# A residual add by accumulating transfers at the output of the first layer

### Which function is being tuned?

```python
y = jnp.concatenate([y_a, y_b], axis=-1) * jax.nn.silu(z)
x = x + gate * (y @ w_out)                    # end of layer 0, context tokens likewise
...
h = rms_norm(x, norm_g) * (1 + scale) + shift # start of layer 1
```

### What does the change do?

VectorE only scales the product by the gate, into one of four buffers instead of two (the two x buffers join the ring). GpSimd then issues a transfer that adds x from memory into that buffer. The store and the square wait for this transfer instead of VectorE's add. The modulation is two tiles behind instead of one, and writes its intermediate to a pair of buffers of its own. ScalarE copies the transposed tile to HT ahead of the square instead of after it. The weights of the next stage (`wload`) are still issued by GpSimd at t == 16, now between the accumulating transfers of tiles 16 and 17.

```diff
-    LXN = [AR.alloc([D], F32), AR.alloc([D], F32)]
+    LXN = [AR.alloc([D], F32), AR.alloc([D], F32)] + XT
-    XB = [XT[0], XT[1], AR.alloc([D], F32), AR.alloc([D], F32)]
+    MT = [AR.alloc([D], F32), AR.alloc([D], F32)]
 def sp_out0:
-        load(0) ... load(17)          # x and ctx tiles into XB
         for t in range(NTL):
-            sp.wait_ge(lo_x, 2 * (t + 1))
-            sp.dma_start(out=xs1[t * 128:(t + 1) * 128, :], in_=LXN[t % 2]).then_inc(d_st[t % 2], 16)
+            sp.wait_ge(d_pl[t % 4], added(t))
+            sp.dma_start(out=xs1[t * 128:(t + 1) * 128, :], in_=LXN[t % 4]).then_inc(d_st[t % 4], 16)
     def pool_out0(pool):
         for t in range(NT):
+            pool.wait_ge(lo_t, 2 * (t + 1))
+            pool.dma_start(out=LXN[t % 4], in_=xsrc(0, t), accum_op=ALU.add).then_inc(d_pl[t % 4], 16)
             if t == 16:
                 pool.wait_ge(lz_pe, 40)
                 wload(pool, W0, d_fz, w_in_d[1], 2048, 512, 512)
                 wload(pool, W0, d_w0, w_in_d[1], 1536, 512)
-            pool_rstd(pool, NT + t, t)
+            if t >= 1:
+                pool_rstd(pool, NT + t - 1, t - 1)
+        pool_rstd(pool, NT + 17, 17)
 def act_out0:
+                if t >= 3:
+                    act_ht(act, NT + t - 3, t - 3)
                 if t >= 1:
                     square1(t - 1)            # waits d_pl[t % 4] instead of lo_x
-                if t >= 3:
-                    act_ht(act, NT + t - 3, t - 3)
 def dve_out0:
-        def residual(t):
-            dve.wait_ge(d_x[t % 4], xt_at['out0', t])
-            if t >= 2: ...
+        def gated(t):
+            if t >= 4:
+                dve.wait_ge(nm_t, NT + t - 3)
+                dve.wait_ge(nm_sq, NT + t - 3)
+                dve.wait_ge(d_st[t % 4], 16 * (t // 4))
             for half in range(2):
                 dve.wait_ge(lo_pe, u + 1)
-                dve.tensor_tensor(LXN[t % 2][:, sl], bank(4 + u % 3), GATE[:, wsel(t), sl], op=ALU.mult).then_inc(lo_t, 1)
-                dve.wait_ge(lo_t, u + 1)
-                dve.tensor_tensor(LXN[t % 2][:, sl], LXN[t % 2][:, sl], XB[t % 4][:, sl], op=ALU.add).then_inc(lo_x, 1)
+                dve.tensor_tensor(LXN[t % 4][:, sl], bank(4 + u % 3), GATE[:, wsel(t), sl], op=ALU.mult).then_inc(lo_t, 1)
         def modulate1(t):                     # XB[t % 4] becomes MT[t % 2]
+            if t >= 2:
+                dve.wait_ge(nm_hb, NT + t - 1)
 ...
                 if t >= 0:
-                    residual(t)
+                    gated(t)
+                if t >= 2:
+                    modulate1(t - 2)
-                if t >= 1:
-                    modulate1(t - 1)
 ...
         for t in (16, 17):
-            residual(t)
-            modulate1(t - 1)
+            gated(t)
+            modulate1(t - 2)
+        modulate1(16)
         modulate1(17)
```

More of the change, by code:

```diff
@@ L252, in build @@
     d_st = [sem(f"store{i}") for i in range(4)]
-    d_ss = [sem(f"shift_scale{i}_landed") for i in range(4)]
+    d_pl = [sem(f"pool_slot{i}_landed") for i in range(4)]
     d_rw, d_ar, d_cg = sem("rows32_landed"), sem("ada_slot_landed"), sem("conv_gate_weights_landed")
@@ L265, in xslot @@
             return t % 4
-        return t % 4 if ph == 'out0' else t % 3
-    for ph, n in (('norm0', NT), ('out0', NT), ('out1', NTL)):
+        return t % 3
+    for ph, n in (('norm0', NT), ('out1', NTL)):
         for t in range(n):
@@ L345, in pool_setup @@
         for i in range(4):
-            pool.dma_start(out=SLOT[i], in_=w_ada_d[0].rearrange("(k q) n -> q k n", q=128)[:, :, i * 512:(i + 1) * 512]).then_inc(d_ss[i], 16)
+            pool.dma_start(out=SLOT[i], in_=w_ada_d[0].rearrange("(k q) n -> q k n", q=128)[:, :, i * 512:(i + 1) * 512]).then_inc(d_pl[i], 16)
         wload(pool, W0, d_cg, w_in_d[0], 512, 512, 512)
@@ L376, in pe_setup @@
             if w == 0:
-                pe.wait_ge(d_ss[blk], 16)
+                pe.wait_ge(d_pl[blk], 16)
             for k in range(KC):
@@ L861, in build @@
                                                     sem("ln_out"), sem("attn_gated"))
-    lo_pe, lo_t, lo_x, d_bc = sem("l0_out_projected"), sem("l0_out_gated"), sem("l0_out_xn"), sem("ada_broadcast")
+    lo_pe, lo_t, d_bc = sem("l0_out_projected"), sem("l0_out_gated"), sem("ada_broadcast")
     AR.off = 0
-    LXN = [AR.alloc([D], F32), AR.alloc([D], F32)]
+    LXN = [AR.alloc([D], F32), AR.alloc([D], F32)] + XT
     LSZ = [AR.alloc([512], F32), AR.alloc([512], F32)]
-    XB = [XT[0], XT[1], AR.alloc([D], F32), AR.alloc([D], F32)]
+    MT = [AR.alloc([D], F32), AR.alloc([D], F32)]
     HB1c = AR.alloc([D], BF16)
@@ L893, in sp_out0, with added @@
             sp.dma_start(out=GATE[:, w, :], in_=ada_rows[w, 0:1024].partition_broadcast(128)).then_inc(d_bc, 16)
[L894 to L903, removed]
-        for t in range(NTL):
-            sp.wait_ge(lo_x, 2 * (t + 1))
-            sp.dma_start(out=xs1[t * 128:(t + 1) * 128, :], in_=LXN[t % 2]).then_inc(d_st[t % 2], 16)
[L907 to L911, removed]
+        for t in range(NTL):
+            sp.wait_ge(d_pl[t % 4], added(t))
+            sp.dma_start(out=xs1[t * 128:(t + 1) * 128, :], in_=LXN[t % 4]).then_inc(d_st[t % 4], 16)
+        for i in range(4):
+            sp.wait_ge(d_st[i], 16 * 4)
+    def added(t):
+        return 16 + 16 * (t // 4 + 1)
     def pool_out0(pool):
         for t in range(NT):
+            pool.wait_ge(lo_t, 2 * (t + 1))
+            pool.dma_start(out=LXN[t % 4], in_=xsrc(0, t), accum_op=ALU.add).then_inc(d_pl[t % 4], 16)
             if t == 16:
@@ L1032, in square1 @@
         def square1(t):
-            act.wait_ge(lo_x, 2 * (t + 1))
+            act.wait_ge(d_pl[t % 4], added(t))
             act.wait_ge(nm_sq, NT + t)
-            act.activation(NJUNK[:], LXN[t % 2], AF.Square, accum_out=SS[:, t:t + 1]).then_inc(nm_sq, 1)
+            act.activation(NJUNK[:], LXN[t % 4], AF.Square, accum_out=SS[:, t:t + 1]).then_inc(nm_sq, 1)
         act.wait_ge(cv_out, 20)
@@ L1098, in residual @@
                 dve.wait_ge(lo_pe, u + 1)
-                dve.tensor_tensor(LXN[t % 2][:, sl], bank(4 + u % 3), GATE[:, wsel(t), sl], op=ALU.mult).then_inc(lo_t, 1)
-                dve.wait_ge(lo_t, u + 1)
-                dve.tensor_tensor(LXN[t % 2][:, sl], LXN[t % 2][:, sl], XB[t % 4][:, sl], op=ALU.add).then_inc(lo_x, 1)
+                dve.tensor_tensor(LXN[t % 4][:, sl], bank(4 + u % 3), GATE[:, wsel(t), sl], op=ALU.mult).then_inc(lo_t, 1)
         def modulate1(t):
             dve.wait_ge(nm_rs, NT + t + 1)
-            dve.wait_ge(lo_x, 2 * t + 2)
-            dve.scalar_tensor_tensor(XB[t % 4], LXN[t % 2], RS[:, t:t + 1], A1[:, wsel(t), :], op0=ALU.mult, op1=ALU.mult).then_inc(nm_t, 1)
+            if t >= 2:
+                dve.wait_ge(nm_hb, NT + t - 1)
+            dve.scalar_tensor_tensor(MT[t % 2], LXN[t % 4], RS[:, t:t + 1], A1[:, wsel(t), :], op0=ALU.mult, op1=ALU.mult).then_inc(nm_t, 1)
             dve.wait_ge(nm_t, NT + t + 1)
@@ L1109, in modulate1 @@
                 dve.wait_ge(nm_tr, NT + t - 2)
-            dve.tensor_tensor(HB1[t % 3], XB[t % 4], S1[:, wsel(t), :], op=ALU.add).then_inc(nm_hb, 1)
+            dve.tensor_tensor(HB1[t % 3], MT[t % 2], S1[:, wsel(t), :], op=ALU.add).then_inc(nm_hb, 1)
         dve.wait_ge(at_y, len(UNITS))
@@ L1169, in st_before @@
     def st_before(t, i):
-        return 16 * ((8 if i < 2 else 0) + len([u for u in range(t) if u % 4 == i]))
+        return 16 * (4 + len([u for u in range(t) if u % 4 == i]))
     def pool_out1(pool):
```

### Where does the old version spend its time?

One profiled execution on the slowest core, in us unless ns is written; L12 is line 12 of the kernel. 1 busy time (PEld: TensorE's weight loads), 2 busy tenths in 40 slices (PEclk: granted clock), 3 DMA queues, 4 the chain that ended last, 5 costly groups with the idle time before them and its releaser, 6 DMA issues.

```text
span 1204.7 us, 19029 instructions; the slowest of 8 cores (1194.9 to 1204.7 us)
## 1 busy us (share of the span) xinstructions
PE 1007.2 (84%) x6260; PEld 409.2 (34%) x6260; DVE 655.0 (54%) x877; ACT 697.0 (58%) x909; POOL 90.9 (8%) x139
## 2 busy tenths in 40 slices
PE   5668878878998998988898986799899999985963
PEld 1234434422332332322343443344343333322421
DVE  0538666644233323241578887543314876867676
ACT  2336753578897998979765653222136676754211
POOL 4111110000000000000011112000100100000001
PEclk9879998889999999999999989799999999988997
DMA  9993462580111110505013336520520403110555
GB/s 177 168 243 58 94 105 37 81 160 19 37 46 37 38 45 12 106 2 141 35 54 110 116 125 152 128 27 1 79 27 1 54 1 63 14 23 1 192 197 188
DMA packets 58331, 96.11 MB, mean 80 GB/s; under 512 B 17399, under 2 KB 39383, under 8 KB 57853
## 3 DMA queue, kind: packets, MB, share of 16 engines
q0 software_dynamic: 37648, 32.18, 20.1%
q1 hardware_dynamic: 20590, 62.72, 16.7%
HBM read 100.53 MB, written 16.81 MB: 97 GB/s over the span
## 4 chain that ended last, share of the span: by engine, by line
PE 51%; DVE 16%; issue 12%; DMA 10%; ACT 8%; POOL 1%; DVEq 1%; another core or an unknown queue 1%; SPq 0%; ACTq 0%; POOLq 0%
PE PS L769 6%; PE PS L1533 6%; PE PS L780 5%; PE PS L785 4%; ACT ARENA L828 4%; DMA YT<-w_ada 4%; PE PS L801 3%; PE PS L947 3%; PE PS L1512 3%; PE PS L1293 2%; PE PS L1285 2%; PE PS L1565 2%; PE PS L1545 2%; PE PS L592 2%; DMA YT<-x 1%
## 5 line engine op out<-in xcount | busy, mean ns | idle before, releaser
L828 ACT ACTIVATE ARENA<-PS 128x1024 bf16<-128x1024 f32 (+1 forms) x296 | 279.8, 1013 | 43.4 <-PE PS L769 42.0
L1623 ACT ACTIVATE ARENA<-PS 128x1024 bf16<-128x1024 f32 (+1 forms) x112 | 108.0, 995 | 54.6 <-PE PS L1545 54.5
L769 PE MATMUL PS<-ARENA 64*128 64x512 bf16 (+1 forms) x592 | 116.5, 391 | 18.3 <-ACT ARENA L828 9.6
L780 PE MATMUL PS<-ARENA 128*64 128x512 bf16 (+1 forms) x592 | 118.3, 396 | 9.4 <-DVE YT L842 9.2
L785 PE MATMUL PS<-ARENA 128*64 128x512 bf16 (+1 forms) x592 | 115.2, 385 | 5.9 <-DVE ARENA L838 5.5
L1533 PE MATMUL PS<-HT,W 128*128 128x512 bf16 (+1 forms) x416 | 96.0, 377 | 0.2 <-ACT ARENA L1601 0.2
L848 DVE TENSOR_SCALAR YT<-PS,VT 128x512 bf16<-128x512 f32 (+1 forms) x20 | 13.9, 697 | 143.8 <-PE PS L801 143.8
L947 PE MATMUL PS<-HT,W 128*128 128x512 bf16 (+1 forms) x320 | 68.9, 370 | 10.2 <-ACT ARENA L1030 6.5
L1186 PE MATMUL PS<-W,YT 128*128 128x512 bf16 x256 | 60.5, 396 | 19.5 <-DVE ARENA L1208 13.0
L769 PEld LDWEIGHTS PS<-ARENA 64*128 64x128 bf16 x592 | 30.4, 93 | 128.6 <-issue 128.6
L964 PE MATMUL PS<-ARENA,YT 128*128 128x512 bf16 x288 | 69.7, 397 | 3.7 <-DVE ARENA L1099 2.1
(11 more groups left out here) (220 smaller groups left out, 1603.0 us busy)
## 6 DMA issues: line engine op xcount, KB each, us to landing
YT<-w_ada POOLq DMA_DIRECT2D x12, 1024.0 KB, 14.2
XTB<-x SPq DMA_DIRECT2D x16, 512.0 KB, 7.7
xs<-ARENA SPq DMA_DIRECT2D x16, 512.0 KB, 2.9
out<-ARENA SPq DMA_DIRECT2D x16, 512.0 KB, 3.0
W<-w_in POOLq DMA_DIRECT2D x6, 1024.0 KB, 29.4
XTB<-xs SPq DMA_DIRECT2D x11, 512.0 KB, 4.5
ARENA<-ARENA SPq DMA_DIRECT2D x64, 82.7 KB, 2.1
ARENA<-x SPq DMA_DIRECT2D x10, 512.0 KB, 4.2
```

The source lines that it names most:

```text
L769: m = pe.matmul(PSt[n % 2][:, h * 512:h * 512 + qn], KT[64 * h:64 * (h + 1), kt * 128:(kt + 1) * 128], QT[64 * h:64 * (h + 1), p, q0:q0 + ...
L780: pe.matmul(bank(4 + u % 2)[64 * h:64 * (h + 1), 0:qn], VA0[:, kt, 128 * h:128 * h + 64], PTs[n % 4][:, h, 0:qn], start=first, stop=last)
L828: act.activation(PTs[n % 4][:, :, 0:qn], PSt[n % 2][:, :].rearrange("p (a n) -> p a n", a=2)[:, :, 0:qn], AF.Exp, scale=0.125).then_inc(at ...
L1623: act.activation(PT[n % 3][:, :, 0:used], PSt[n % 2][:, :].rearrange("p (h q) -> p h q", h=2)[:, :, 0:used], AF.Exp).then_inc(ne_a, 1)
```

### How long did it take before?

| what | us |
|---|---|
| median of 3 runs (lowest to highest) | 1207.08 (1205.27 to 1209.73) |
| the profiled execution, its own time | 1206.25 |
| span of its slowest core (core 5) | 1204.7 |
| spans of all cores | 1194.9 to 1204.7 |
| PE busy, whole span | 1007.2 (84%) |
| ACT busy | 697.0 (58%) |
| DVE busy | 655.0 (54%) |
| POOL busy | 90.9 (8%) |

### Did it help?

Slower: a run takes 1.5% more time than it did.

The changed kernel takes 1223.5 us (median of 4 runs, 1219.64 to 1230.13) where the kernel before took 1208.4 beside it (1205.27 to 1212.4). The ratio is 1.0149 with a 95% interval of 1.0100 to 1.0198: slower by 12 to 24 us.

The account below looks back on a forecast made before the run. TensorE (113.7 of 130 us busy) and VectorE (107.3) shared the loop's limit; without the add TensorE sets the pace. 10 us won in the loop against 15 lost at the end, about 5 more: 1212 us, range 1198 to 1227.

Parts of the forecast that it names:

- VectorE and the loads of x set the pace, and TensorE would do so without the add: Loop over tiles: removing VectorE's 36 adds (25 us) and the load waits leaves TensorE limiting, with 16.3 us idle to give.
- 10 us would be won in the loop: Loop over tiles: 10 of TensorE's 16.3 us idle time are won; the rest stays with waits on ScalarE.
- the transfer, estimated at 6 to 8 us, mostly hides: Loop: ScalarE's square waits for the accumulating transfer, 6 to 8 us, about one tile's period, so mostly hidden.
- the end costs 15 us more because the last transfer stands behind the weights: Stage end: last accumulating transfer queues behind two weight loads on GpSimd; tile 16 to end 29 us instead of 14.
- The way to the other side that was named: Stage end: tile 17's transfer passes beside the weights, end costs 6 us, loop wins all 16: about 1197 us.

### Why was the prediction right in direction and too small in size?

The main cause of the measured loss is an order: the modulation was moved one tile back while the transpose that reads it was left where it was. With the transpose moved back by a tile too, the kernel takes 0.998 of the time before instead of 1.0149. The prediction was 1212 us, 5 more than before; measured were 15 more in the medians (1208.4 to 1223.5). The time lies in the range of 1198 to 1227, but no term of the prediction has a loop that gets longer. In part the direction is luck: the end cost what was forecast, but where the loop does win, with the transpose moved, the kernel is no slower than before. That it is slower by more than 0.5% comes from the step that failed.

**That VectorE and the loads of x set the pace, and TensorE would do so without the add: right of the engines, wrong of the order.** The add (36 times 0.693 us, 25 us) went, and VectorE fell from 107 to 86 busy us of 130. With the transpose one tile later the loop, from tile 0's scaling to the last, took 130.0 us where the kernel before took 145.9. Of these 16 us, 10.7 are idle time of TensorE (23.6 to 12.9), about the 10 that the prediction took. The rest is busy time (122.3 to 116.6) for the same products at a higher granted clock (0.95 to 0.97), a term that the prediction did not have.

**That 10 us would be won in the loop: the step that failed.** The loop lost 8 us (145.9 to 153.8); counted to tile 16 only, where the prediction ends it, it lost 3 (141.2 to 144.2). The prediction counted busy time and did not follow who waits for whom after the reordering. In the kernel before, tile t-3 was modulated a whole tile before its transpose. Now VectorE modulates it right behind the scaling of tile t-1, and TensorE must transpose it before projecting tile t. Projection, scaling, modulation and transpose became one ring; TensorE waited 22.4 us for the modulation before tile 16 on core 5, where it had waited 7.2.

In full blocks 3.6 us of z products per tile hid the ring; in the last block these take 1.9 us and TensorE waited 1.9 us a tile, and after it there are none and it waited 3.6. That makes 10 of the 22.4 us. The other 12 arose at the changes of block, 3.5 to 5.1 us each, where the modulation also stands behind VectorE's wait for ScalarE, and ScalarE's for a transfer. TensorE's earlier waits, for VectorE and ScalarE, went as these came: in the whole loop its idle time grew by only 3 us (23.6 to 26.5). The other 5 us are its busy time, 122.3 to 127.0 for the same products, at a granted clock of 0.91 instead of 0.95.

Three runs show it. The transpose moved by a tile took the ratio from 1.0149 to 0.9980, and the same move without the change gave 1.0002. With the modulation put ahead of the scaling, which cuts the ring alone, the loop took 146.2 us, as long as before the change.

On the clock: in the profile of the changed kernel 0.72 of full speed is granted around the projection behind such a wait, where 1.00 was granted while TensorE stood idle for 3 us before it; the first line is the wait, the second the projection, both of core 5 (start and end, length, busy us with the number of instructions of TensorE's matmuls and weight loads, VectorE, ScalarE and GpSimd, then the granted clock, the DMA share and GB/s):

```profile
747.00:750.00 3.00, 0.18 (x4) 0.21 (x5) 2.40 (x2) 0.00 (x0) 2.25 (x3) 1.00 0.46 83
750.00:756.00 6.00, 5.57 (x24) 2.23 (x21) 1.02 (x2) 2.06 (x3) 0.33 (x1) 0.72 0.59 158
```

The 0.72 lies between the two levels of 1.2 and 2.4 GHz (0.5 and 1), so part of the projection ran at the lower one. The loss by it is in the 5.2 us, 1.6 more than the 3.6 at the upper level.

**That the transfer, estimated at 6 to 8 us, mostly hides: right inside the loop once there is slack, wrong at its end.** It landed 5.5 us after its issue in the middle of the loop, and with a tile of slack for the transpose TensorE stood idle for only 7.5 of the 118 us up to tile 16. Between tiles 16 and 17 that same kernel waited 5.6 to 6.4 us on most cores: in the last two tiles ScalarE's square, which waits for the transfer, still stands ahead of the copy that TensorE needs. Where the modulation was put ahead of the scaling, without the slack, none of the 16 us was won: the wait for the transfer passes through ScalarE to VectorE once a block, at the longest 8.3 us, and from there to the transpose.

**That the end costs 15 us more because the last transfer stands behind the weights: right in size, right of the transfer, not the whole of it.** From tile 16 to the end it is 28 us instead of 14; predicted were 29. The weights were issued 1 us after tile 16's scaling, the last sum landed 20 us later (16 to 17 and 3 were predicted), and the rest took 7.5 (8.5 predicted). The last transfer took 10.8 us instead of 5.5. The Trainium skill, "DMA: Bandwidth & Descriptors", section "SWDGE vs HWDGE vs iDMA", says that accumulating and casting transfers can only be issued by GpSimd and that only one queue is allocated for these. The traces fit this: the transfer behind the weights took 10.8 us, and put ahead of them, with the weights issued 0.6 us behind it, it took 6.5.

But the queue was not the only thing that held the end. With the weights put after the last transfer the ratio stayed at 1.0145, because the engines meet at the end of the stage and GpSimd came to the meeting only when its weight loads had landed (11.2 us after its last work). What this points to is the time of issue: the weights, which hold the DMA engines for some 17 us, are issued 1 us after tile 16's product is scaled; in the kernel before they were issued 6 us before tile 16's add was done. And half of the last transfer's time is its own: 5.5 us, where VectorE's add took 0.7, would stand there without any weights.

**Taken together.** The loop lost 8 us and the end, counted from the last scaling, 9.5: 17 us, where the ratio gives 12 to 24. Counted as the prediction does, to and from tile 16, it is 3 and 14. With the slack the change wins 16 us in the loop and gives 11 back at the end; of these 5 us a gain of 2 is left in the ratio, 0.998, whose interval just reaches 1. The way to the other side that was named (a queue that lets the last transfer pass, 1197 us) did not come about. Whether weights issued earlier would save the 11 us stays open, and so does what the copy ahead of the square in the last two tiles would save; neither was tried.

### What carries over to other kernels?

When a step is moved back by a tile, move its readers too, or check in each engine's program order that a tile of slack is left between the step and whoever reads it; otherwise work that was off the path closes a ring with the busiest engine. Look also at the last tiles outside the loop: an order that was turned round inside it can stand there as it was. Count freed busy time as won only after following the ring of waits that is left. And a load that the engines wait for at the end of a stage sets that end by its issue time: putting it behind the last urgent transfer only moves the wait.

### What was not expected of the hardware?

- GpSimd's drain (the instruction with which it comes to the meeting at the end of a stage) lasted until its own transfers were done, as far as two traces show it: 11.2 and 10.9 us from the end of its last work, in two kernels whose weight loads were issued after the last adding transfer; in the second, with the transpose moved as well, it passed 2 us after the DMA engines had fallen idle. In the changed kernel, where the weights had landed before, GpSimd's whole wait at the meeting was 5.4 us, and that for ScalarE.
- An accumulating transfer costs little more of the DMA engines' time than a plain load. Moving 9.4 MB from the plain queue to GpSimd's added 3.3 points of share there (20.1% of 1204.7 us to 23.4% of 1225.4, 45 us) and took 3.4 points from the other (16.7% to 13.3%, 38 us): about 4.7 us per MB against 4.0, if the other transfers of both queues cost the same in the two kernels. In latency it was 5.5 us from issue to landing against 4.1 to 4.3 for the plain loads.
